# One encoder layer with a mixture of experts: where the first tile's weight splits stand against the numbering of tokens and tiles

**Profile.** The page is one execution under the profiler, slowest core; times in us unless marked ns, Lnnn a source line. Parts: engine busy times, 40 slices in busy tenths (PEclk is TensorE's granted clock), DMA queues, the critical chain, the costliest instruction groups (busy, mean ns, idle before and its releaser), DMA issues.

```text
span 766.5 us, 10054 instructions
## 1 busy us (share of the span) xinstructions
PE 730.7 (95%) x3744; PEld 572.9 (75%) x3744; DVE 513.0 (67%) x652; ACT 399.8 (52%) x493; POOL 171.7 (22%) x107
## 2 busy tenths in 40 slices
PE   3889999999999999999999989999999999999995
PEld 3567677777888788888888567888888888888852
DVE  2635643901554445796409879999998999999917
ACT  4422125223636437323225269777777777777713
POOL 0003233333223133348750110000000000100030
PEclk9999999999999999999999599999999999999998
DMA  9992577747614720576711589999999999996445
GB/s 314 300 292 81 170 245 248 244 137 219 156 43 158 199 83 28 192 238 245 294 35 59 211 350 395 390 392 388 398 377 393 399 396 401 393 397 250 137 172 213
DMA packets 79904, 192.24 MB, mean 251 GB/s; under 512 B 14382, under 2 KB 55606, under 8 KB 73724
## 3 DMA queue, kind: packets, MB, share of 16 engines
q1 hardware_dynamic: 72916, 171.95, 63.6%
q0 software_dynamic: 4272, 11.31, 4.0%
q10 hardware_dynamic: 2680, 8.49, 2.7%
HBM read 179.10 MB, written 16.83 MB: 256 GB/s over the span
## 4 chain that ended last, share of the span: by engine, by line
PE 77%; DVE 10%; ACT 5%; SPq 4%; DMA 2%; issue 1%; DVEq 0%; ACTq 0%; POOLq 0%
PE psum L838 62%; PE psum L922 2%; ACT xbuf L1487 2%; SPq L681 2%; PE psum L1243 2%; ACT xbuf L1495 2%; PE psum L955 2%; SPq L648 2%; PE psum L1096 2%; DVE moe_low L2282 1%; PE psum L908 1%; DVE xbuf L1915 1%; DVE stat L1920 1%; DMA slot<-ada_w 1%; PE psum L1119 1%; PE psum L1348 1%
## 5 line engine op out<-in xcount | busy, mean ns | idle before, releaser
L2398 POOL TENSOR_TENSOR low_ring<-front_ring,high_ring 128x1024 fp32r<-128x1024 f32 x49 | 119.4, 2441 | 261.9 <-ACT high_ring L1392 261.9
L1392 ACT ACTIVATE high_ring<-front_ring 128x1024 fp32r<-128x1024 f32 x51 | 53.9, 1056 | 173.4 <-PE psum L838 123.4
L2282 DVE TENSOR_TENSOR moe_low<-front_ring,half_high 128x2048 fp32r<-128x2048 f32 x48 | 109.3, 2290 | 12.6 <-ACT half_high L1576 12.2
L838 PE MATMUL psum<-h_low,high_ring 128*128 128x512 f32 x288 | 107.2, 390 | 0.0
L838 PE MATMUL psum<-half_high,xsT_low 128*128 128x512 f32 x256 | 102.1, 399 | 2.6 <-DVE moe_low L2282 1.2
L838 PE MATMUL psum<-half_high,xsT_high 128*128 128x512 f32 x256 | 100.3, 392 | 0.0
L838 PE MATMUL psum<-moe_low,xsT_high 128*128 128x512 f32 x256 | 100.2, 391 | 0.0
L1576 ACT ACTIVATE half_high<-front_ring 128x2048 fp32r<-128x2048 f32 x48 | 91.8, 1917 | 11.4 <-PE psum L838 9.8
L838 PE MATMUL psum<-h_high,low_ring 128*128 128x512 f32 x224 | 91.2, 407 | 1.2 <-DVE low_ring L1783 1.2
L838 PE MATMUL psum<-h_high,high_ring 128*128 128x512 f32 x224 | 87.3, 390 | 0.0
L2282 DVE TENSOR_TENSOR moe_low<-slots,half_high 128x2048 fp32r<-128x2048 f32 x32 | 73.1, 2287 | 1.0 <-ACT half_high L1576 0.9
(11 more groups left out here) (324 smaller groups left out, 1310.1 us busy)
## 6 DMA issues: line engine op xcount, KB each, us to landing
front_ring<-w_down SPq DMA_DIRECT2D x16, 2048.0 KB, 11.3
front_ring<-w_in SPq DMA_DIRECT2D x34, 512.0 KB, 6.0
xbuf<-ada_w SPq DMA_DIRECT2D x32, 512.0 KB, 4.5
slot<-w_gate SPq DMA_DIRECT2D x8, 2048.0 KB, 10.8
front_ring<-w_up SPq DMA_DIRECT2D x8, 2048.0 KB, 10.9
slots<-w_up SPq DMA_DIRECT2D x8, 2048.0 KB, 11.2
slots<-w_gate SPq DMA_DIRECT2D x8, 2048.0 KB, 10.5
y_rows<-inout ACTq DMA_DIRECT2D x15, 512.0 KB, 10.8
```

Of the source, the lines that this page charges most:

```text
L838: mm = pe.matmul(out, lhs(a, k), rhs(b, k), start=(start and k == 0 and a == 1), stop=(stop and k == count - 1 and (a, b) == (0, 0)))
L1392: act.activation(dst, src.rearrange("p (k n) -> p k n", k=KD), ACT.Copy).then_inc(high_ready, 1)
L2282: dve.tensor_tensor(low_of(slot, h), half_of(slot, h), half_high[place].bitcast(F32), ALU.subtract).then_inc(low_dve, 1)
L2398: pool.tensor_tensor(low, src, high.bitcast(F32), ALU.subtract).then_inc(low_ready, 1)
```

**Timings so far.**

| what | value |
|---|---|
| median of three runs | 768.28 us |
| the profiled execution's own time | 768.36 us |
| its span in the profile | 766.5 us |
| PE busy | 730.7 us (95%) |
| DVE busy | 513.0 us (67%) |
| ACT busy | 399.8 us (52%) |
| chain that ended last: PE, all lines | 77% of the span |
| chain that ended last: PE, the split products (L838) | 62% of the span |

**Reference program.**

```python
g_logits = t @ rg_w + rg_b                       # 4 groups
grp = argmax(g_logits)
e_in_grp = (t @ re_w + re_b)[grp]                # 4 experts of the group
top_v, top_i = top_k(e_in_grp, 2)
for e in range(16):
    he = silu(t @ w_gate[e]) * (t @ w_up[e])
    out += dense_w[:, e] * (he @ w_down[e])
```

**Modification.** It moves work between the engines' queues around the first tile. On DVE, the numbering of slots and the list for further tiles (now `number_slots`) stood ahead of all low parts; now both low parts of the gate weight come right behind the token numbers, then the low part of the tile's rows, then the up weight's two, and only then `number_slots` and `number_tiles`. `number_tiles` itself is unchanged and still ends with a wait for `ids_more`. On PE, the matmuls for `ids_more` move from behind `turn_x(0, 1)` to behind `turn_x(1, 1)`, which follows the first tile's two expansions. On ACT, the high parts of the up weight move ahead of the emptying of the rows, and the last of them waits for `logit3` in place of `ids_more`, since the table `hot_place` is moved off the buffer that it fills. The fillers become four in place of five.

```diff
-        hot_place = placed_over("hot_place", "hm", 0, [P, 2 * TT, P])[:, :, :]
+        hot_place = placed_over("hot_place", "inout", 3072, [P, 2 * TT, P])[:, :, :]
...
-            keep_clock(5, bank("x1T3.1"), xbuf[:, 0, 0:COLS])
+            keep_clock(4, bank("x1T3.1"), xbuf[:, 0, 0:COLS])
...
             turn_x(0, 1)
-            token_numbers("ids_more", hot_more, 5, 2 * MAX_PAIRS - N_EXP)
             expand(None, 0, GATE, True)
             expand(None, 0, UP)
             turn_x(1, 1)
+            token_numbers("ids_more", hot_more, 5, 2 * MAX_PAIRS - N_EXP)
             pe.wait_ge(he_ready, 1)
             turn_he(0)
...
-            act.wait_ge(xT_full, 1)
-            empty_x()
-            wait_emptied(act, "ids")
             act.wait_ge(h2_stored, 16 * TT)
             act.wait_ge(zeros_stored, 16)
             high_half(None, 2, UP, 0, 1)
-            wait_full(act, "ids_more")
+            wait_full(act, "logit3")
             high_half(None, 3, UP, 1)
+            act.wait_ge(xT_full, 1)
+            empty_x()
...
             emptied(dve.tensor_scalar(ids[:, 0:N_EXP], bank("ids", N_EXP), float(2 * TOK), None, ALU.add))
-            link(dve.scalar_tensor_tensor(out=place, in0=div, scalar=-float(P), in1=rk, op0=ALU.mult, op1=ALU.add))
...
-            places(place)
+            def number_slots():
...
+                places(place)
...
             low_half(0, 0, GATE, 0)
+            low_half(1, 1, GATE, 1)
             split_x(0)
-            low_half(1, 1, GATE, 1)
-            number_tiles()
             low_half(2, 2, UP, 0)
             low_half(3, 3, UP, 1)
+            number_slots()
+            number_tiles()
             weigh_choices()
             low_of_tile(1, 1, GATE, 0)
             gated(0, 0, first_count(UP, 1))
```

More of the change, by code:

```diff
@@ L2213, in _ @@
-            link(dve.tensor_tensor(begin, begin, eid, ALU.subtract))
-            link(dve.scalar_tensor_tensor(out=begin, in0=div, scalar=1.0, in1=begin, op0=ALU.min, op1=ALU.mult))
-            link(dve.tensor_tensor(tile, begin, eid, ALU.add))
-            over = 2 * MAX_PAIRS - N_EXP
[L2218 to L2222, removed]
@@ L2223, in _ @@
-            dve.tensor_tensor(hot_more, is_tile.rearrange("p (n t) s -> p n t s", n=2),
-                              token.to_broadcast([P, 2, TT, over]), ALU.mult).then_inc(hot_slots_ready, 1)
-            places(place)
+            over = 2 * MAX_PAIRS - N_EXP
+            def number_slots():
+                link(dve.scalar_tensor_tensor(out=place, in0=div, scalar=-float(P), in1=rk, op0=ALU.mult, op1=ALU.add))
+                link(dve.tensor_tensor_scan(ends, lc["ones"][:, 0:N_EXP], tiles, 0.0, ALU.mult, ALU.add))
+                link(dve.tensor_tensor(starts, ends, tiles, ALU.subtract))
+                pick(begin, starts)
+                link(dve.scalar_tensor_tensor(out=begin, in0=begin, scalar=float(N_EXP - 1), in1=div,
+                                              op0=ALU.add, op1=ALU.add))
+                link(dve.tensor_tensor(begin, begin, eid, ALU.subtract))
+                link(dve.scalar_tensor_tensor(out=begin, in0=div, scalar=1.0, in1=begin, op0=ALU.min, op1=ALU.mult))
+                link(dve.tensor_tensor(tile, begin, eid, ALU.add))
+                wide = [P, 2 * TT, over]
+                is_tile = mvf[:, 128:128 + 2 * TT * over].rearrange("p (m s) -> p m s", m=2 * TT)
+                link(dve.tensor_tensor(is_tile, lc["iota"][:, N_EXP:2 * MAX_PAIRS].rearrange("p (a s) -> p a s", a=1)
+                                       .to_broadcast(wide), tile.rearrange("p (m a) -> p m a", a=1).to_broadcast(wide),
+                                       ALU.is_equal))
+                dve.tensor_tensor(hot_more, is_tile.rearrange("p (n t) s -> p n t s", n=2),
+                                  token.to_broadcast([P, 2, TT, over]), ALU.mult).then_inc(hot_slots_ready, 1)
+                places(place)
```

**Forecast.** PE was taken to bind from the first tile to the expert stage's end, behind a PE-DVE ramp. DVE's late low part added 1.9 us (770.2 us); half clock raised the loss to about 4.4 us: 772.5 us, range 767.0 to 776.0.

**Effect.** Slower: a run takes 0.71% more time than it did.

With the change the kernel took 773.21 us (median of five runs, 771.48 to 773.74), before it 768.28 us (765.68 to 768.76). The ratio is 1.0071, with a 95% interval of 1.005 to 1.0091: slower by about 5 us. The profiled execution took 773.74 us, with a span of 771.9 us where it was 766.5.

A forecast was written before the change was run, and what follows sets the result against it.

The forecast's parts named there:

- a loss in two parts: Ramp between PE and DVE: late low part plus 1.9 us; with half clock the loss grows to about 4.4 us.
- the list done at 456.4: PE makes the further list only behind both expansions and the second tile's turning, near 456.4 us; DVE waits for it.
- DVE idle for 2.6 us: DVE is done with slots and tiles near 453.8 us and stands still for 2.6 us until the further list.
- the gated product near 460: On DVE, behind weighing (1.2 us) and a low part (2.2 us), it starts near 460 instead of 457.30 us.
- DVE's next binding low part: The low part PE waits for behind the gated product: ready near 470.3 instead of 468.42 us, plus 1.9 us.
- the earlier start: First tile: four fillers end about 1.3 us earlier, the gather lands then, first expansion near 443.4 instead of 444.66 us.
- The forecast of half clock: Behind PE's idle of about 4 us, some 7 us of the second tile's products run at half rate; held likelier.
- one earlier pause: In the kernel before, PE had 0.53 us of work in 2 us, followed by half clock until about 441 us.

**Why the prediction was right, and where it missed.**

The forecast was 772.5 us, slower, with a loss in two parts, a wait and a lower clock behind it; 773.21 us was measured. Both parts are there. That the sum came so near is in part luck, as two misses went opposite ways.

**The main cause: DVE waits, in its program order, for a list that PE now makes too late.** The matmuls of the list for further tiles were moved behind both expansions of the first tile and the turning of the second tile's rows, while DVE still waited for that list ahead of the weighing of choices, a low part (what is left of a weight half behind its rounded copy, which DVE subtracts) and the first tile's gated product, for which PE waits. The trace after shows DVE idle for 2.67 us until the list was done (457.55 us) and the gated product at 461.06 instead of 457.30 us. The decisive run moved only that wait, to just behind the gated product: 768.79 us, at 1.0016 times the kernel before (1.0004 to 1.0029), where the whole change stood at 1.0071 (1.005 to 1.0091). Of the 4.23 us that the profiled executions lost between the token numbers and the end of the second tile's expansions, it gave back 3.92 (40.69 to 36.77 us).

**The sizes.** The prediction had the list done at 456.4, DVE idle for 2.6 us, the gated product near 460 and DVE's next binding low part ready at 470.3 us; the trace has 457.55, 2.67, 461.06 and 471.3. The intervals were sized well, and all stood about 1 us late: 0.8 us because the first tile did not start as early as forecast, and 0.46 us because this execution came to the token numbers later. So DVE's low part was ready 2.9 us later than before the change (468.42), where 1.9 was forecast, and the lower clock cost 1.8 us on top, where 2.5 was forecast. The spans of the profiled executions differ by 5.4 us; the 0.7 us that remain lie in the last tile, and no term of the forecast had them. The forecast terms also add up to 772.7 us and not to the 772.5 that was written down.

**The step that missed: the earlier start.** The prediction let the gather land when four fillers were done, and the first expansion begin at 443.4 instead of 444.66 us, 1.26 us earlier. It began at 444.62; counted from the token numbers, 0.5 us was won. The gathers' timing was taken over from a trace in which DVE ran short instructions beside them; with the two 128x2048 low parts in that place POOL took 2.21 and 1.85 us to issue them instead of 1.05 and 1.01, and the rows came later. With the low parts moved away again, the gathers took 1.05 and 1.01 us, and from the token numbers to the first expansion it was 8.31 instead of 9.09 us (9.59 before the change). That run, which kept the late list and the late wait, took 771.27 us, at 1.0059 times the kernel before: the low parts beside the gathers are a small part of the loss and not its main cause.

**The forecast of half clock came true, on thin ground.** After a pause of 4.25 us the granted clock went from 1.00 to 0.50, which is 1.2 instead of 2.4 GHz, and was back at full at 468 us. This is the direction that the Trainium skill gives on the page "TensorE: Matmul & The Clock Gate", in Part 1 on the HAM clock gate: "the default state is throttled, and activity releases the throttle"; the trace agrees with its 0.50. Four fillers (matmuls whose result nobody reads) put into the pause kept the clock at 1.00: the stretch from the gated product to the end of the second tile's expansions took 13.37 us instead of 15.16, and the kernel 770.96 us. The other 2 us and more are the wait itself. The prediction's 2.5 us came from some 7 us of products at half rate; in the trace the products ran at half rate for about 5 us (462.57 to 467.5 us). Its ground was one earlier pause, with 0.53 us of work in 2 us, that half clock had followed. That pause does not always bring it: in the run with the four fillers the same place, with 0.35 us of work from 430 to 432 us, was followed by 1.00 until 442 us.

**Why it reaches the end.** From the second tile's last expansion to the end of the expert stage, PE ran without a wait before the change: from there to the end of the span were 294.97 us before and 294.92 us with the wait moved, so a delay there is carried through whole. The first tile's expansions did end earlier with the change (455.87 instead of 457.19 us, PE's waits for low parts being gone), but PE spent that gain waiting for the gated product.

**What to carry to other kernels.**

When work is moved later on one engine, look for every wait on it that stands in another engine's program order, and ask what stands behind that wait. Here the list serves only the tiles behind the sixteenth, and in every trace POOL gathered rows for just sixteen tiles, so nobody read it; the place of one wait for it cost 4 us. Moving that wait gave back nearly the whole loss, while the rest of the change won nothing: with the wait moved the kernel still stood at 1.0016 times the one before. A run that moves the wait and also takes the low parts away from the gathers was not made, so it stays open whether the 0.8 us at the start would then reach the end. A pause made by a wait can cost twice, first as time and then as a lower clock when PE starts again, so it is worth computing its length ahead.

**What the runs showed of the hardware.**

POOL's issue of an indirect gather depends on what DVE does meanwhile. The first two took 1.05 and 1.01 us beside short instructions, 2.21 and 1.85 us (2.22 in one trace) beside two 128x2048 float32 subtractions, in three profiles with that order, and 1.05 and 1.01 again when the order was put back. The five traces hold 80 such gathers of a tile's rows: 68 took 0.98 to 1.05 us, and each of the 12 longer ones ended 0.86 to 0.93 us behind the end of a low part that ran beside it, as if POOL had to wait for that instruction to end; two stood through two low parts in a row and took 5.37 and 5.38 us. One of the 12, from the kernel with the wait moved:

```profile
456.04 2.28 DVE L2287 TENSOR_TENSOR moe_low<-slots,half_high 128x2048 fp32r<-128x2048 f32 x1
457.55 1.64 POOL L2454 DMA_INDIRECT inout<-h_rows,ids  x1 [12.56 <-PE psum L1243]
```

The low part ended at 458.32 us and the issue at 459.19. The Trainium skill, page "GPSIMD Engine Reference", section "Key points", says of the engine that it "Shares its SBUF interfaces with VectorE", with contention where a DVE instruction has two inputs in SBUF, as the low parts have; the runs agree with the direction, but do not show by themselves that this interface is the reason.

A pause does not have to be long for the clock to fall: with the wait moved, 1.41 us of idle PE, behind turning matmuls and eight matmuls of 8 columns, was also followed by 0.50 (460 to 462 us). At another place 1.41 us ahead of the first expansion was followed by 1.00 (446 to 450 us in the kernel after), so the length of the pause alone did not decide it.
